# Residual low parts on VectorE around the choice of experts, one memory slab ahead of two norms, one tile's turns behind the last output product, squares one per row

### What is the reference?

```python
h = layer_norm(x, ln_in_g, ln_in_b)
mix = hybrid_mixer(h, ...)              # 8 windowed heads + 8 dilated heads, each group RMS-normed, then w_out
h = layer_norm(ALPHA * h + mix, ln1_g, ln1_b)
xa = memory_cross_attention(h, mem, xq, xkv, xo)          # 4 heads, 256 memory tokens
h = layer_norm(ALPHA * h + xa, ln2_g, ln2_b)
ff = hierarchical_moe(h, ...)           # best of 4 groups, then top 2 of its 8 experts; each expert a SwiGLU
h = layer_norm(ALPHA * h + ff, ln3_g, ln3_b)
```

### Which lines change?

The low parts of the normed tokens move from GpSimd to VectorE: three tiles ahead of the choice of experts, the fourth between the choice and the use of TensorE's counts. Two steps of the gate's computation move behind the first `pick_rows`. The turns of tile 1 (`h2T` 2 and 3) come behind the last product of `xo`, and ScalarE empties both. The residuals of slab `xv1` come ahead of the norms of tiles 2 and 3, and ScalarE empties the second bank of `xv`. The squares of group A, and the scaling of its half of Y, are done one tile in each of four steps of `m`.

```diff
-PLAN = [..., ("xv", 2, "AD", None),
+PLAN = [..., ("xv", 2, "AA", None),
...
-        ..., ("xo", 7, "DD", None), ("h2T", 4, "AD", (5, 6, 7, 5)),
-        ("xo", 1, "DD", None), ("h2T", 2, "AA", None), ("h2T", 2, "AD", None)]
+        ..., ("xo", 7, "DD", None), ("h2T", 2, "AD", (5, 6)),
+        ("xo", 1, "DD", None), ("h2T", 2, "AA", (7, 5)), ("h2T", 2, "AA", None), ("h2T", 2, "AD", None)]
@@ GpSimd @@
-            def split_h2(t):
-                pool.wait_ge(hi2_ok, t + 1)
-                nc.gpsimd.tensor_tensor(h2_lo[:, t, :], H[:, t, :], h2_hi[:, t, :].bitcast(F32), ALU.subtract).then_inc(lo2_ok, 1)
             for t in range(NT):
-                if t == 2:
-                    split_h2(0)
                 layer_rstd(2 * NT + t)
-            for t in range(1, NT):
-                split_h2(t)
-            pool.wait_ge(lo2_ok, NT)
+            pool.wait_ge(hi2_ok, NT)
@@ ScalarE @@
             split_hi("xv1")
             for i in my_jobs("xv"):
                 job_copy(job_of("xv", i), ...)
-                for j in range(2 * i, 2 * i + 4):
-                    tile_hi("hT", j, aT_hi)
-                if i == 0:
+                if i:
+                    for j in range(4 * i - 4, 4 * i):
+                        tile_hi("hT", j, aT_hi)
+                if i == 1:
                     split_hi("qa")
...
                 if m == 20:
                     act.wait_ge(y_ok, 4)
                     load_norm(1, ln1_g, ln1_b)
-                    for t in range(NT):
-                        sum_squares(0, t)
+                if 20 <= m < 24:
+                    sum_squares(0, m - 20)
...
                 if i == 6:
+                    split_h2(2)
                     logit_copy(2)
                 job_copy(job_of("h2T", i), ...)
             logit_copy(3)
-            split_h2(2)
             split_h2(3)
@@ VectorE @@
+            split_lo("xv1")
             norm_apply(2)
             norm_apply(3)
-            split_lo("xv1")
+            for j in range(4):
+                tile_lo("hT", j, aT_hi, aT_lo)
+            split_lo("qa")
+            for j in range(4, 8):
+                tile_lo("hT", j, aT_hi, aT_lo)
             for i in my_jobs("xv"):
-                if i == 3:
-                    for j in range(4, 8):
-                        tile_lo("hT", j, aT_hi, aT_lo)
                 job_copy(job_of("xv", i), ...)
-                if i == 1:
-                    for j in range(4):
-                        tile_lo("hT", j, aT_hi, aT_lo)
-                    split_lo("qa")
...
-                if m == 23:
+                if 26 <= m < 30:
+                    t = m - 26
                     dve.wait_ge(rms_ok, 1)
-                    for t in range(NT):
-                        nc.vector.tensor_scalar(Y[:, t, 0:512], ..., rms[:, t:t + 1], None, ALU.mult).then_inc(yn_ok, 1)
+                    nc.vector.tensor_scalar(Y[:, t, 0:512], ..., rms[:, t:t + 1], None, ALU.mult).then_inc(yn_ok, 1)
...
                 if i == 6:
-                    for j in range(4):
+                    for j in range(2):
                         h2_copy(j)
             for i in range(6, 8):
                 h2_copy(i)
+            def split_h2(t):
+                dve.wait_ge(hi2_ok, t + 1)
+                nc.vector.tensor_tensor(h2_lo[:, t, :], H[:, t, :], h2_hi[:, t, :].bitcast(F32), ALU.subtract).then_inc(lo2_ok, 1)
+            for t in range(3):
+                split_h2(t)
...
             nc.vector.engine_nop().then_inc(chosen_ok, 1)
-            tt(small[:, 4, :], small[:, 3, :], small[:, 2, :], ALU.subtract).then_inc(gexp_in, 1)
-            link(stt(both, top2, 2.0, top1, ALU.mult, ALU.add))
-            link(tt(by_group(tmp), member(both), group(gsel), ALU.mult))
+            split_h2(3)
             dve.wait_ge(pos_done, 1)
...
             pick_rows(slice(0, 2))
+            tt(small[:, 4, :], small[:, 3, :], small[:, 2, :], ALU.subtract).then_inc(gexp_in, 1)
+            link(stt(both, top2, 2.0, top1, ALU.mult, ALU.add))
+            link(tt(by_group(tmp), member(both), group(gsel), ALU.mult))
@@ TensorE @@
-            for i in range(4):
+            for i in range(2):
                 transpose_h("h2T", i, 2)
             dense_out("xo", 7, "xo1", yT_hi, aT_lo)
+            for i in range(2, 4):
+                transpose_h("h2T", i, 2)
```

More of the change, by code:

```diff
@@ L39 @@
 TZ0 = 384
-PLAN = [("memT", 4, "BB", None), ("xk", 8, "AD", None), ("bias", 2, "DD", None), ("xv", 2, "AD", None),
+PLAN = [("memT", 4, "BB", None), ("xk", 8, "AD", None), ("bias", 2, "DD", None), ("xv", 2, "AA", None),
         ("hT", 4, "BB", None), ("xv", 1, "A", None), ("hT", 4, "BB", None), ("xv", 1, "D", None), ("qa", 4, "AD", None), ("ka", 1, "A", None), ("va", 1, "D", None), ("qb", 4, "AD", None),
@@ L1102, in _ @@
                     divide(m // 4 - 1)
-                if m == 23:
+                if 26 <= m < 30:
+                    t = m - 26
                     dve.wait_ge(rms_ok, 1)
-                    for t in range(NT):
-                        nc.vector.tensor_scalar(Y[:, t, 0:512], Y[:, t, 0:512], rms[:, t:t + 1], None,
-                                                ALU.mult).then_inc(yn_ok, 1)
+                    nc.vector.tensor_scalar(Y[:, t, 0:512], Y[:, t, 0:512], rms[:, t:t + 1], None, ALU.mult).then_inc(yn_ok, 1)
             for i in range(4):
```

### What does the profiler show before the change?

The page is one execution under the profiler, slowest core; times in us unless marked ns, Lnnn a source line. Parts: engine busy times, 40 slices in busy tenths (PEclk is TensorE's granted clock), DMA queues, the critical chain, the costliest instruction groups (busy, mean ns, idle before and its releaser), DMA issues.

```text
span 1015.5 us, 15926 instructions
## 1 busy us (share of the span) xinstructions
PE 951.8 (94%) x5120; PEld 592.0 (58%) x5121; DVE 439.9 (43%) x1128; ACT 270.5 (27%) x561; POOL 81.4 (8%) x121
## 2 busy tenths in 40 slices
PE   6989999898899998994999999999999999999986
PEld 6878887566688985873544444444444444444442
DVE  3963223676558335377342433332233322333316
ACT  4433112867540233112211111112111121111110
POOL 0100000400002000035010000000000000000001
PEclk9999999999999999997999999999999999999997
DMA  9753223112213211248289999999999998999935
GB/s 347 260 134 120 84 83 98 59 36 80 84 34 111 91 33 66 69 162 335 68 310 421 420 421 421 421 423 421 419 423 422 422 421 345 421 422 423 422 110 219
DMA packets 55758, 255.90 MB, mean 252 GB/s; under 512 B 9312, under 2 KB 11360, under 8 KB 31136
## 3 DMA queue, kind: packets, MB, share of 16 engines
q1 hardware_dynamic: 49888, 248.60, 61.5%
q0 software_dynamic: 2752, 4.20, 1.2%
q10 hardware_dynamic: 3072, 2.46, 0.9%
HBM read 248.89 MB, written 11.34 MB: 256 GB/s over the span
## 4 chain that ended last, share of the span: by engine, by line
PE 86%; DVE 7%; ACT 3%; issue 2%; DMA 1%; POOL 1%; SPq 0%; ACTq 0%; DVEq 0%; POOLq 0%
PE PS L1830 23%; PE PS L1840 12%; PE PS L1446 9%; PE PS L1447 9%; PE PS L1448 9%; PE PS L1755 8%; PE PS L1553 2%; PE PS L1769 2%; PE PS L1569 2%; PE PS L1881 1%; PE PS L1668 1%; DVE w_lo L977 1%; PE PS L1832 1%; PE PS L1436 1%; PE PS L1656 1%
## 5 line engine op out<-in xcount | busy, mean ns | idle before, releaser
L1832 PE MATMUL PS<-units,Q 128*64 128x512 f32 x560 | 245.9, 592 | 0.0
L1830 PE MATMUL PS<-units,Q 128*64 128x512 f32 x400 | 175.9, 592 | 0.0
L1840 PE MATMUL PS<-units,Q 128*64 128x512 f32 x280 | 126.6, 596 | 5.9 <-DVE Q L1385 5.9
L1842 PE MATMUL PS<-units,Q 128*64 128x512 f32 x280 | 127.0, 598 | 0.0
L1830 PEld LDWEIGHTS PS<-units,Q 128*64 128x64 f32 x400 | 54.5, 137 | 105.8 <-issue 105.6
L1370 DVE TENSOR_TENSOR Q<-lnB,PS 64x256 f32<-64x256 f32 x70 | 26.8, 422 | 139.9 <-ACT lnB L886 139.9
L886 ACT ACTIVATE lnB<-PS 64x256 f32<-64x256 f32 x70 | 23.1, 381 | 217.5 <-PE PS L1832 217.5
L1832 PEld LDWEIGHTS PS<-units,Q 128*64 128x64 f32 x560 | 76.5, 137 | 0.0
L1840 PEld LDWEIGHTS PS<-units,Q 128*64 128x64 f32 x280 | 35.7, 136 | 68.6 <-issue 66.7
L1446 PE MATMUL PS<-aT_hi,w_hi 128*128 128x512 f32 (+1 forms) x200 | 71.4, 357 | 0.0
L1448 PE MATMUL PS<-aT_hi,w_lo 128*128 128x512 f32 (+1 forms) x200 | 71.0, 355 | 0.0
(11 more groups left out here) (263 smaller groups left out, 1644.5 us busy)
## 6 DMA issues: line engine op xcount, KB each, us to landing
units<-in_w_up SPq DMA_DIRECT2D x64, 1024.0 KB, 15.6
units<-in_w_down SPq DMA_DIRECT2D x64, 1024.0 KB, 13.5
units<-in_w_gate SPq DMA_DIRECT2D x48, 1024.0 KB, 14.5
H<-in_w_gate SPq DMA_DIRECT2D x16, 1024.0 KB, 15.1
units<-in_w_in SPq DMA_DIRECT2D x4, 2048.0 KB, 8.3
units<-in_xkv SPq DMA_DIRECT2D x3, 2048.0 KB, 14.2
units<-in_w_out SPq DMA_DIRECT2D x2, 2048.0 KB, 7.8
units<-in_xq SPq DMA_DIRECT2D x2, 2048.0 KB, 8.2
```

Of the source, the lines that this page charges most:

```text
L1830: nc.tensor.matmul(PS[0:HALF, s, :], xgT(u)[:, k, slots], gate[:, k, :], start=(k == 0), stop=(k == KC - 1))
L1832: last = nc.tensor.matmul(PS[HALF:P, s, :], xgT(u)[:, k, slots], up_w(u)[:, k, :], start=(k == 0), stop=(k == KC - 1))
L1840: nc.tensor.matmul(PS[0:HALF, 5 + s, :], hidT(u)[:, k, slots], down_w(u)[:, k, 0:512], start=(k == 0), stop=(k == FC - 1))
L1842: last = nc.tensor.matmul(PS[HALF:P, 5 + s, :], hidT(u)[:, k, slots], down_w(u)[:, k, 512:1024], start=(k == 0), stop=(k == FC - 1))
```

### How long did it take before?

| what | before |
|---|---|
| median of 3 runs | 1019.38 us (1016.76 to 1019.65) |
| profiled execution | 1017.18 us, its span 1015.5 us |
| TensorE (PE) busy | 951.8 us, 94% |
| VectorE (DVE) busy | 439.9 us, 43% |
| ScalarE (ACT) busy | 270.5 us, 27% |
| GpSimd (POOL) busy | 81.4 us, 8% |
| DMA, mean over the span | 252 GB/s |
| DMA, most slices of the expert loop | 420 to 423 GB/s |
| chain that ended last | PE 86%, DVE 7%, ACT 3%, POOL 1% |

### What did the forecast say?

In the expert loop the weight stream fills the DMA engines and TensorE is busy, so the loop keeps its length. Savings ahead of it, 0.8 + 3.5 + 4.9 = 9.2 us off 1019.4, give 1010.2 us, range 1006.0 to 1014.5.

### Did it help?

The edit saved 1.1% of the run time.

The changed kernel took 1007.60 us (median of 4 runs, 1007.47 to 1008.04), against 1019.51 us of the kernel before in the same session (4 runs, 1016.76 to 1019.93). The ratio is 0.989, with a 95% interval of 0.9872 to 0.9907.

A forecast was written before the change was run, and what follows sets the result against it.

The forecast's parts named there:

- The three stages that the forecast priced: All ahead of the expert loop: memory slab 0.8 us, squares and scaling of Y 3.5 us, choice of experts 4.9 us.
- what is won ahead of the expert loop arrives at the end: Expert loop: weight stream fills the DMA engines and TensorE is busy, so its length stays and an earlier start ends earlier.
- The choice of experts, 4.9 us: Norms and choice ahead of the expert loop: without GpSimd's subtractions slowing VectorE, 4.9 us saved in all.
- The choice itself: VectorE's choice of experts: runs 4.0 us shorter without GpSimd's subtractions.
- the mis-sized step: Start of the choice of experts: 1.2 us earlier, from logits 2.0 us earlier less 0.8 us of subtractions sticking out.
- The logits: Ahead of the choice: TensorE's order lets them come only about 2.0 us earlier than 466.66 us.
- the three subtractions: On VectorE ahead of the choice: about 1.2 us each, of which some 0.8 us in all sticks out.
- The fourth subtraction: On VectorE behind the choice: outlasts TensorE's counting by 0.35 us.
- The order of the turns: TensorE's order ahead of the choice: lets the logits come only about 2.0 us earlier.
- The squares and the scaling, 3.5 us: Mixer: TensorE waits about 3 us for four squares of 0.73 us; spreading them and Y's rescaling saves 3.5 us together.
- The memory slab, 0.8 us: Memory stage: xv1 residuals ahead of the norms and the bank-freeing copy on ScalarE save 0.8 us.

### Why the forecast held, and where its terms were off

The kernel got 11.9 us faster by the medians (1019.5 to 1007.6 us) and 9.5 us by the two profiled executions; the forecast was 9.2 us, with 1010.2 us and a range of 1006.0 to 1014.5 us. The main cause of the measured outcome is that GpSimd no longer subtracts while VectorE norms and chooses: the lag from the end of the cross attention (VectorE's first residual of the second half of `xo`) to the start of the gather shrank from 43.64 to 38.20 us, by 5.44 us. Moving the low parts to VectorE on the kernel before, with ScalarE's copy of tile 2 ahead of the logits and the gate's two steps behind the first `pick_rows`, shortened that lag by 5.34 us and the kernel by 5.9 us. Putting the subtractions back in the changed kernel, with ScalarE's copy where it was, lengthened it by 4.67 us and the kernel by 4.7 us; the gate's two steps stayed moved there, so they carry at most the 0.77 us that are left.

That 9.5 us lies so near 9.2 us is partly luck. The three stages that the forecast priced gave 8.69 us in these two traces (5.44, 2.96 and 0.29). TensorE's clock early in the mixer added 1.57 us, which no term held; a later start of the memory stage took 0.47 us back, and the gather 0.36 us.

**That what is won ahead of the expert loop arrives at the end.** Right: the loop and all behind it took 525.66 us before and 525.60 us after.

**The choice of experts, 4.9 us.** The forecast was that VectorE crawls while GpSimd subtracts, and that both its norms and the choice get their time back. The mechanism was right. A two-input operation of VectorE that starts while GpSimd subtracts waits for GpSimd's end and then runs: in the kernel before, the norm's second pass took 3.31 us beside a subtraction of 2.37 us and takes 1.29 us now, and two operations on 16 columns took 2.23 and 2.06 us against 0.18 and 0.17 us. The one-input maximum or minimum between those two took 0.17 us in either kernel, so it was not VectorE as a whole that stood still. The Trainium skill, page "SBUF — State Buffer", section "Who interferes with whom", states this: a VectorE instruction with two SBUF inputs contends with a GpSimd instruction that reads SBUF, the later one blocking for the whole of the other, while a reduce never contends; the traces agree, with 2.23 and 0.17 us side by side. The same subtraction took GpSimd 2.34 to 2.38 us and VectorE 1.16 to 1.22 us. The Trainium skill, page "GPSIMD Engine Reference", section "4.1 Engine selection", gives about twice as slow for two inputs, which those rows bear out.

The parts of the 4.9 us came out as follows. The choice itself ran 3.95 us shorter (4.0 forecast). It started 1.95 us earlier, where 1.2 us was forecast: this was the mis-sized step. The logits were ready 2.5 us earlier (2.0 forecast), the three subtractions stick out by 0.66 us (0.8 forecast), and the first operation now follows without the 0.1 us that it waited before. The fourth subtraction and its like behind the choice cost 0.45 us (0.35 forecast). Together 5.45 us.

What the forecast did not see is that the place of ScalarE's copy of tile 2, which releases a subtraction, matters beside the engine. With the subtractions back on GpSimd but that copy ahead of the logits, only one operation of the choice was slow, the lag to the gather was 41.02 us and the kernel took 1010.1 us; with the copy behind the logits as well, two were slow, the lag was 42.87 us and the kernel took 1012.3 us. So the copy's place alone takes one of two subtractions off the choice. The order of the turns, which the forecast held to limit the logits, hardly matters once VectorE subtracts: with all four turns ahead of the last product again the gather came 0.11 us later. With GpSimd subtracting it seems to matter more: there the choice still started 0.70 us earlier than in the kernel before, though no kernel has the turns alone moved.

**The squares and the scaling, 3.5 us.** The forecast was that TensorE waits about 3 us for four rows of squares on ScalarE, and for the scaling. Right in kind, 2.96 us by the traces. The squares in one step cost 2.08 us when put back (1010.25 us for the kernel), not the 3 us that four rows of 0.73 us suggest; the scaling has the other 0.88 us by subtraction.

**The memory slab, 0.8 us.** The forecast was that the low parts of the slab, which stood on the path to the turns, cost less there once they come ahead of two norms and ScalarE empties the bank. They don't leave the chain: all four of them stand on it, followed by the two norms. This is the chain of waits of the changed kernel, VectorE's residuals, norms and the first low part of a turn, then the product that waited:

```profile
46.50 4.54 DVE w_lo L969 x4
51.03 1.21 DVE H L953
...
53.47 1.29 DVE H L953
...
55.98 0.69 DVE aT_lo L978
56.67 0.04 issue
56.72 0.50 PE PS L1444
57.22 0.27 PE PS L1445
57.49 0.43 PE PS L1446
57.92 0.43 PE PS L1444
```

TensorE's product waits for VectorE either way. Counted from ScalarE's copy of the first `xk`, it started on the chain at 33.54 us instead of 34.73 us, so 1.19 us were won there, more than forecast. From that product to the last copy of `xv`, however, the stage took 15.15 us instead of 14.25 us, and only 0.29 us was left. Part of this is the clock: behind the wait eight matmuls of the chain take 0.39 to 0.43 us each, against five in the kernel before, and the next ones 0.23 to 0.24 us; the rest is not accounted for. Putting the memory stage alone back cost 0.53 us. The sign is not safe: in the kernel with only the subtractions put back, which has the new memory stage, the product started at 33.55 us as well, but thirteen matmuls took 0.41 to 0.43 us (clock 0.50 over 56 to 62 us, against 0.72), and the stage took 49.95 us, more than the 48.98 us of the kernel before.

**What no term held.** 1.57 us of the difference between the profiled executions is TensorE's clock early in the mixer: at its lower level for a part of the execution before (0.72 on the mean of 182 to 188 us), at full speed in the one after, with no edit there. From the first exponential to the scores of the dilated heads, three traces with the full clock took 35.44 us each: the changed kernel and the two with GpSimd's subtractions put back. Five with the lower clock took 36.97 to 37.01 us: the kernel before, the ones with the turns, the squares or the memory stage put back, and the one with the low parts moved on the kernel before. What decides it was not settled. The spread of the times fits in part: kernels whose trace has the lower clock there spread over 1.4 to 3.2 us in four runs, those without over 0.4 to 0.6 us. But with the low parts moved on the kernel before, the two slower runs have the higher mean clock (0.988 against 0.986), so the clock is not all of that spread.

The gather gave 0.36 us back, and this too goes with the clock: the same 54 matmuls ran at 0.77 on the mean instead of 0.80, and over all eight traces this stretch goes from 11.2 us at 0.85 to 12.3 us at 0.77. The later start of the memory stage, 0.47 us, lies ahead of what was edited; that mark lies anywhere from 22.36 to 23.85 us in the eight traces.

The 2.4 us between the 9.5 us of the profiles and the 11.9 us of the medians is that the profiled execution before was one of its quicker ones (1017.2 us in a spread of 1016.8 to 1019.9 us); in two later sessions of seven runs each that kernel's median was 1018.1 and 1017.9 us, against which the gain would be 10.3 to 10.5 us if the changed kernel stayed where it was. Why that kernel spreads by 3 us is not shown.

### What carries over to other kernels?

When a tiny operation takes microseconds in a trace, look at what another engine does in the same microseconds before counting it as work: here 2 us stretches on 16 columns were VectorE waiting for GpSimd. An "offload" to GpSimd of an operation with SBUF inputs is free only while VectorE has no two-input work on SBUF; the cure can be to do it on VectorE (1.2 us), or to move what releases it (a copy on ScalarE) so that it falls into a gap. Spread a block of small side work over the steps of a pipeline, but price it by the wait that it makes, not by its length, and check which instruction inherits the place on the chain. And when the total agrees with the forecast, add up the stages: a change of clock in a stage that nobody edited can stand in for a term that fell short.

### What did the runs show of the hardware?

- VectorE's stall behind a subtraction of GpSimd lasts to the end of that instruction and passes over one-input operations: 2.23 us, then 0.17 us for a reduction, then 2.06 us, beside two subtractions of 4.64 us in all.
- GpSimd's own small table operations (0.14 to 0.35 us each), which now run beside the choice, left VectorE's 16- and 32-column operations at 0.17 to 0.19 us, but for one of 0.29 us instead of 0.17 us that stands beside GpSimd's last one (0.95 us).
- TensorE's clock after the same 5 us stretch (3.11 us busy) was at the lower level in the traces of some kernels and not in others; at 182 to 188 us that was worth about 1.6 us of a kernel of 1007 us, which is more than two of the parts of this change.
- The stall goes the other way too. In the changed kernel GpSimd's first step of the reciprocal root, on 128x1, takes 1.31 us where it starts 0.05 us behind the norm's first pass on VectorE (1.28 us, two inputs), and took 0.22 us the one time that it started first. VectorE then stands idle for the root: 0.84 us in three of the four norms, and 0.53 us in the fourth, where the next step of the root met the pass and took 1.55 instead of 0.57 us. This wait is still in the changed kernel.

The two lengths of that step, on GpSimd's timeline of the changed kernel:

```profile
437.86 0.22 POOL L544 TENSOR_SCALAR rstd<-meanvar 128x1 f32<-128x1 f32 x1 [3.65 <-DVE meanvar L946]
443.35 1.31 POOL L544 TENSOR_SCALAR rstd<-meanvar 128x1 f32<-128x1 f32 x1 [3.64 <-DVE meanvar L946]
```
